# Attention scores as three 64-row passes on alternating halves of the array, in place of two passes on stacked operands

### What is the reference?

```python
def diff_attention(q1, q2, k1, k2, v, lam, bias_table):
    def block(i):                       # 128 queries; chunk-causal, chunks of 64
        def probs(qb, k):
            s = jnp.einsum('bqhd,bkhd->bhqk', qb, k).astype(jnp.float32) * scale + bias
            s = jnp.where(allowed, s, -jnp.inf)
            return jax.nn.softmax(s, axis=-1)
        p = probs(qb1, k1) - lam * probs(qb2, k2)
        return jnp.einsum('bhqk,bkhd->bqhd', p.astype(v.dtype), v)

def dsa_attention(q, k, v, iq, ik, iw, bias_table, k_sel):
    ...
        _, sel = lax.top_k(score, k_sel)
        s = jnp.einsum('bqhd,bqkhd->bhqk', qb, kg).astype(jnp.float32) * scale
        s = jnp.where(valid[:, None], s + bias, -jnp.inf)
        p = jax.nn.softmax(s, axis=-1)
    ...
```

### What was edited?

The stacked operands, the DMA copies of k's high parts and their waits are gone. Both heads' high parts of q and k lie in their own 64 partitions of one tile (q_high, k_high), the low parts replace q and k in place, and GpSimd splits with two 128-partition instructions per half in place of five (q) and four (k) on 64 partitions. The scores of a step take three passes (high*high, high*low, low*high) of 64 rows, and in each pass m = 0 and m = 1 follow one another, on rows 0 to 63 and 64 to 127, into their own banks. scores() now makes both units of a step, behind the bank waits of both, and attend() calls it once, behind the first two turns of the step in hand, where the first unit used to come ahead of them.

```diff
-    STACKS_AT = [[(w_raw_at + 4 * WIDTH, bias_at + ROW, bias_at + 2 * ROW),
...
+    HIGHS_AT = [[(w_raw_at + 4 * WIDTH, bias_at + ROW), (w_hi_at, w_hi_at + ROW)],
...
-            def copy_keys(ph, b):
-
-                _, k0, k1 = stacks[ph][b % 2]
-                sp.wait_ge(kh_made, ph * BLOCKS + b + 1)
-                sp.dma_start(k0[HEAD:P, :].bitcast(f32), k0[0:HEAD, :].bitcast(f32)).then_inc(kh_copied[b % 2], 16)
-                sp.dma_start(k1[0:HEAD, :].bitcast(f32), k1[HEAD:P, :].bitcast(f32)).then_inc(kh_copied[b % 2], 16)
...
             def split_q(ph, b, half):
 
                 c = slice(half * HALF, (half + 1) * HALF)
-                q1, k0, _ = stacks[ph][b % 2]
-                part = q_part[:, :] if b == 0 else k0[0:HEAD, c]
-                link(rounded(q1[HEAD:P, c], qT[HEAD:P, b, c]))
-                link(rest(q1[0:HEAD, c], qT[HEAD:P, b, c], q1[HEAD:P, c]))
-                link(rounded(part, qT[0:HEAD, b, c]))
-                link(rest(qT_r[HEAD:P, b, c], qT[0:HEAD, b, c], part))
-                ins = rounded(qT_r[0:HEAD, b, c], qT[0:HEAD, b, c])
+                qh, _ = highs[ph][b % 2]
+                link(rounded(qh[:, c], qT[:, b, c]))
+                ins = rest(qT_r[:, b, c], qT[:, b, c], qh[:, c])
                 if half == 1:
                     ins.then_inc(split, 1)
                     pool.wait_ge(split, ph * BLOCKS + b + 1)
             def split_k(ph, b, half):
 
                 c = slice(half * HALF, (half + 1) * HALF)
-                _, k0, k1 = stacks[ph][b % 2]
-                link(rounded(k0[0:HEAD, c], kT[0:HEAD, b, c]))
-                link(rounded(k1[HEAD:P, c], kT[HEAD:P, b, c]))
-                link(rest(kT_r[0:HEAD, b, c], kT[0:HEAD, b, c], k0[0:HEAD, c]))
-                ins = rest(kT_r[HEAD:P, b, c], kT[HEAD:P, b, c], k1[HEAD:P, c])
+                _, kh = highs[ph][b % 2]
+                link(rounded(kh[:, c], kT[:, b, c]))
+                ins = rest(kT_r[:, b, c], kT[:, b, c], kh[:, c])
                 if half == 1:
...
-            def scores(ph, s, m):
+            def scores(ph, s):
 
                 b, i = place_of(ph, s)
                 length = P * (i + 1)
-                u = (ph * STEPS + s) * 2 + m
-                if ph == 1 and bank_free[u] < 2 * STEPS or bank_free[u] < 0:
-
-                    end = score_bank[u] + (1 if length <= HALF else 2)
-                    pe.wait_ge(bank_moved, moved[(A_GROUPS, B_GROUPS)[ph][-1]] + end)
-                if bank_free[u] >= 0:
-                    pe.wait_ge(exp_done, bank_free[u] + 1)
-                rows = slice(HEAD * m, HEAD * m + HEAD)
-                if s % TILES == 0 and m == 0:
+                units = [(ph * STEPS + s) * 2 + m for m in range(2)]
+                for u in units:
+                    if ph == 1 and bank_free[u] < 2 * STEPS or bank_free[u] < 0:
+
+                        end = score_bank[u] + (1 if length <= HALF else 2)
+                        pe.wait_ge(bank_moved, moved[(A_GROUPS, B_GROUPS)[ph][-1]] + end)
+                    if bank_free[u] >= 0:
+                        pe.wait_ge(exp_done, bank_free[u] + 1)
+                if s % TILES == 0:
                     pe.wait_ge(kh_made, ph * BLOCKS + b + 1)
-                    pe.wait_ge(kh_copied[b % 2], 32 * (ph * BLOCKS // 2 + b // 2 + 1))
                     pe.wait_ge(split, ph * BLOCKS + b + 1)
-                q1, k0, k1 = stacks[ph][b % 2]
-                q, k = (qT_r[:, b, :], k0) if m == 0 else (q1, k1)
+                qh, kh = highs[ph][b % 2]
                 qt = slice(i * P, (i + 1) * P)
                 masked = ph == 1 and i >= SEL0
                 if masked:
                     pe.wait_ge(mask_made, TILES - SEL0)
                 for c in range(0, length, HALF):
                     w = min(HALF, length - c)
-                    o = score_of(u, c, c + w)
-                    pe.matmul(o, q[:, qt], k[:, c:c + w], start=True, stop=False)
                     near = max(c, length - BAND)
                     banded = masked and near < c + w
-                    ins = pe.matmul(o, q[rows, qt], kT_r[rows, b, c:c + w], start=False, stop=not banded)
+                    ks = slice(c, c + w)
+                    passes = ((qh[:, qt], kh[:, ks]), (qh[:, qt], kT_r[:, b, ks]), (qT_r[:, b, qt], kh[:, ks]))
+                    for n, (q, k) in enumerate(passes):
+                        for m in range(2):
+                            rows = slice(HEAD * m, HEAD * m + HEAD)
+                            ins = pe.matmul(score_of(units[m], c, c + w), q[rows, :], k[rows, :], start=n == 0,
+                                            stop=n == 2 and not banded)
+                            if n == 2 and c + w == length and not banded:
+                                ins.then_inc(s_ready, 1)
                     if banded:
                         mk = mask[:, score_off[i] + near:score_off[i] + c + w]
-                        ins = pe.matmul(score_of(u, near, c + w), identb[:, :], mk, start=False, stop=True)
-                ins.then_inc(s_ready, 1)
+                        for m in range(2):
+                            ins = pe.matmul(score_of(units[m], near, c + w), identb[:, :], mk, start=False,
+                                            stop=True)
+                            if c + w == length:
+                                ins.then_inc(s_ready, 1)
 
...
             def attend(ph):
 
                 lag = 1 if ph == 0 else 0
-                scores(ph, 0, 0)
-                scores(ph, 0, 1)
+                scores(ph, 0)
                 for s in range(STEPS + lag):
                     t = s - lag
                     qs = quads[ph, t] if t >= 0 else []
-                    if s + 1 < STEPS:
-                        scores(ph, s + 1, 0)
                     if t == 0:
                         pe.wait_ge(bank_moved, moved[(A_GROUPS, B_GROUPS)[ph][-1] + 1])
                     for quad in qs[0:2]:
                         turn(ph, t, quad)
                     if s + 1 < STEPS:
-                        scores(ph, s + 1, 1)
+                        scores(ph, s + 1)
                     for k, quad in enumerate(qs):
                         if 2 <= k + 1 < len(qs):
                             turn(ph, t, qs[k + 1])
```

More of the change, by code:

```diff
@@ L126, in build @@
     ROW = 4 * SEQ
-    STACKS_AT = [[(w_raw_at + 4 * WIDTH, bias_at + ROW, bias_at + 2 * ROW),
[L128 to L134, removed]
+    HIGHS_AT = [[(w_raw_at + 4 * WIDTH, bias_at + ROW), (w_hi_at, w_hi_at + ROW)],
+                [(w_raw_at + 4 * WIDTH, probs_x_at), (big_hi_at + 7 * ROW, big_lo_at + 7 * ROW)]]
+    highs = [[[place(f"{name}_{ph}_{b}", [P, SEQ], f32r, at=at)[0]
+               for name, at in zip(("q_high", "k_high"), HIGHS_AT[ph][b])]
+              for b in range(2)] for ph in range(2)]
     w_tail, _ = place("w_tail", [P, 2, WIDTH], f32, at=w_hi_at + 2 * ROW)
@@ L238, in build @@
         kh_made = sem("kh_made")
-        kh_copied = [sem(f"kh_copied{r}") for r in range(2)]
         split = sem("split")
@@ L400, in _ @@
                 load_chunk(n)
-            for b in range(BLOCKS):
-                copy_keys(0, b)
             sp.wait_ge(s_ready, units_before(0, BLOCKS - 1))
@@ L410, in _ @@
                 load_chunk(n)
-            copy_keys(1, 0)
             load_chunk(CHUNKS)
@@ L415, in _ @@
             load_chunk(CHUNKS + 2)
-            copy_keys(1, 1)
             for n in range(CHUNKS + 3, CHUNKS + 9):
                 load_chunk(n)
-            copy_keys(1, 2)
             for n in range(CHUNKS + 9, CHUNKS + 15):
                 load_chunk(n)
-            copy_keys(1, 3)
             load_chunk(CHUNKS + 15)
```

### Where does the old version spend its time?

The page is one execution under the profiler, slowest core; times in us unless marked ns, Lnnn a source line. Parts: engine busy times, 40 slices in busy tenths (PEclk is TensorE's granted clock), DMA queues, the critical chain, the costliest instruction groups (busy, mean ns, idle before and its releaser), DMA issues.

```text
span 879.3 us, 11664 instructions
## 1 busy us (share of the span) xinstructions
PE 844.3 (96%) x4041; PEld 652.1 (74%) x4041; DVE 644.1 (73%) x1465; ACT 311.7 (35%) x686; POOL 305.6 (35%) x370
## 2 busy tenths in 40 slices
PE   3999999999999998999999999999999999999996
PEld 2765788888885656666788888887787878778885
DVE  4517999999997788775699999996556565624443
ACT  7317412122225545453513131315444444512221
POOL 5210222222555373610325555547783700120000
PEclk9999999999996969585999999999999999999998
DMA  6114111111200000020111111110312000022221
GB/s 225 42 33 155 37 49 48 48 49 50 71 0 1 25 0 25 24 86 0 49 49 48 48 48 49 48 48 26 96 25 73 25 1 1 2 84 96 95 94 51
DMA packets 21466, 44.54 MB, mean 51 GB/s; under 512 B 3064, under 2 KB 5792, under 8 KB 21280
## 3 DMA queue, kind: packets, MB, share of 16 engines
q1 hardware_dynamic: 21408, 43.79, 16.7%
HBM read 33.04 MB, written 6.55 MB: 45 GB/s over the span
## 4 chain that ended last, share of the span: by engine, by line
PE 91%; DVE 3%; ACT 2%; issue 1%; DMA 1%; POOL 0%; SPq 0%; DVEq 0%; ACTq 0%
PE psum L859 44%; PE psum L962 12%; PE psum L1020 10%; PE psum L927 8%; PE psum L944 6%; PE psum L924 6%; PE psum L892 2%; PE psum L930 1%; PE psum L822 1%; DVE probs L1202 1%; ACT x_junk L627 1%; PE psum L1000 1%; DVE small L1150 1%; ACT probsT_B L724 1%; DMA xs<-in_x 1%
## 5 line engine op out<-in xcount | busy, mean ns | idle before, releaser
L475 POOL TENSOR_TENSOR w_lo<-w_raw,w_hi 128x512 fp32r<-128x512 f32 (+1 forms) x72 | 89.8, 1248 | 260.9 <-ACT w_hi L613 260.7
L1128 DVE MATCH_REPLACE8 score<-top,score 128x384 f32<-128x384 f32 (+2 forms) x192 | 165.8, 876 | 0.0
L1123 DVE MAX8 top<-score 128x8 f32<-128x384 f32 (+2 forms) x192 | 155.6, 879 | 1.1
L613 ACT ACTIVATE w_hi<-w_raw 128x512 fp32r<-128x512 f32 (+1 forms) x72 | 44.1, 613 | 273.8 <-PE psum L859 273.8
L859 PE MATMUL psum<-big_hi,w_hi 128*128 128x512 f32 (+1 forms) x304 | 119.0, 392 | 0.3 <-POOL w_lo L475 0.3
L859 PE MATMUL psum<-big_lo,w_hi 128*128 128x512 f32 (+1 forms) x304 | 118.5, 390 | 0.0
L859 PE MATMUL psum<-big_hi,w_lo 128*128 128x512 f32 (+1 forms) x304 | 118.3, 389 | 0.0
L859 PE MATMUL psum<-w_hi,big_hi 128*128 128x512 f32 x256 | 99.6, 389 | 0.0
L859 PE MATMUL psum<-w_lo,big_hi 128*128 128x512 f32 x256 | 99.6, 389 | 0.0
L859 PE MATMUL psum<-w_hi,big_lo 128*128 128x512 f32 x256 | 99.6, 389 | 0.0
L713 ACT ACTIVATE probs<-psum,small 128x384 f32<-128x384 f32 (+7 forms) x112 | 82.9, 741 | 43.9 <-DVE small L1169 43.1
(11 more groups left out here) (143 smaller groups left out, 1443.5 us busy)
## 6 DMA issues: line engine op xcount, KB each, us to landing
w_raw<-in_w_in SPq DMA_DIRECT2D x64, 256.0 KB, 2.6
xs<-in_x SPq DMA_DIRECT2D x8, 512.0 KB, 6.7
k_high_twice<-k_high_twice SPq DMA_DIRECT2D x16, 256.0 KB, 3.7
xres<-in_x SPq DMA_DIRECT2D x8, 512.0 KB, 3.7
out_y<-y_out SPq DMA_DIRECT2D x16, 256.0 KB, 2.1
w_tail<-in_w_out SPq DMA_DIRECT2D x10, 256.0 KB, 2.6
bias_scratch<-band SPq DMA_DIRECT2D x1, 2304.0 KB, 6.9
bias<-bias_scratch SPq DMA_DIRECT2D x12, 128.0 KB, 2.7
```

The source lines that it names most:

```text
L475: pool.tensor_tensor(w_lo[:, r, 0:cols], w_raw[:, r, 0:cols], w_hi[:, r, 0:cols].bitcast(f32), ALU.subtract).then_inc(w_lo_made, 1)
L613: act.activation(w_hi[:, n % SW, 0:cols], w_raw[:, n % SW, 0:cols], ACT.Copy).then_inc(w_hi_made, 1)
L1123: ins = dve.max(top8[:, i - SEL0, :], sc)
L1128: ins = dve.match_replace(sc, top8[:, i - SEL0, :], sc, TAKEN)
```

### What were the times without the change?

| | |
|---|---|
| time, median of 2 runs | 873.09 us (872.57 to 873.61) |
| profiled execution: time, span | 881.09 us, 879.3 us |
| PE busy, PE weight loads busy | 844.3 us (96%), 652.1 us (74%) |
| DVE, ACT, POOL busy | 644.1, 311.7, 305.6 us |
| chain that ended last, by engine | PE 91%, DVE 3%, ACT 2% |
| of it L927 and L924 (score passes) | 8% and 6% |
| phase 0, phase 1 | about 265 to 425 us, about 604 to 777 us |

### What happened to the run time?

New time over old: 1.0179, so slower.

The changed kernel takes 896.2 us, median of 11 runs; beside it the kernel before takes 882.2 us, median of 10. The ratio is 1.0179, 95% interval 1.0138 to 1.022: slower by 1.8%. All ratios here leave disturbed executions out, in which TensorE got a lower clock and the time was some per cent longer.

The account below looks back on a forecast made before the run. TensorE was taken to bound both attention phases. The sum was 873 us plus 30 for phase 0 and 5 for phase 1, rounded down to 905 us, 8 in 10 between 858 and 940.

Parts of the forecast that it names:

- The direction: Whole kernel: slower by over 2% at a chance of 0.6; within 2% 0.2, faster by over 2% 0.2.
- the main mechanism: Both phases: both units start together behind turns and exps, so softmax latency (2.5 to 3.8 us a phase 1 step) shows.
- The split over the phases: Phase 0 loses 25 to 35 us over four blocks, phase 1 loses 0 to 10 us; counted as 30 and 5.
- the term that was held for the small one: Phase 1: TensorE gain about eaten, as only weigh hides the softmax; 0 to 10 us lost, clock-lowering waits included.
- The gain on TensorE: Score passes: a 512-key chunk takes 0.8 to 1.0 us, not about 1.65; some 30 us off TensorE per phase.
- Its reason: Score passes: two start 0.41 us apart, most of it an exposed weight load; pairs share the array.
- the loop of a long step: Phase 0: combine, softmax, exp, scores and softmax again take 9.7 us a long step, 6.7 before; about 2 us lost each.
- combine itself: Phase 0, long-step loop: VectorE's combine was put at 2.25 us of the 9.7 us.
- The VectorE work from the scores to the next combine: Phase 0, long-step loop: far_min and soften again 1.6 us, invert and factor 0.7 us.
- the scores of 1024 keys: Phase 0, long-step loop: the scores were put at about 2.3 us of the 9.7 us.
- the scores wait for the exps that free their banks: Between long steps: units take two of five banks each, so next scores start only when exp of m = 1 is done.
- The strongest way to the other side: Both phases: dense pairs end phase 0's half clock, latency stays hidden, 15 to 20 us kept each, about 838 us.

### Why the kernel is slower, and where the prediction was right and wrong

**The main cause.** The change makes the two score units of a step (two heads, or the two softmaxes of one head) in one block. Before, one unit stood ahead of the transposes of the step in hand and one behind them, so TensorE had scores to make both while VectorE and ScalarE did the softmax of the next step and while the transposed probabilities were copied to SBUF; one block covers one of the two. That is the reading that fits the waits. In the second attention phase TensorE stands idle for 25 us where it stood idle for 3, and its busy time falls by only 8 us (170 to 161), as its mean granted clock fell too, from 1.00 to 0.93. On the chain of waits of that phase TensorE has 46 us less (166 to 120), and VectorE, ScalarE and gaps between engines have 59 us more (8 to 67): 13 us longer, 173 to 186 us, and with 2 us of the first phase that is the whole loss.

That the other engines' latency sets this phase is shown by leaving a piece of it out: without the minimum over the far keys, one VectorE step of 0.29 to 0.97 us per unit, the changed kernel took 869.3 us and the second phase 159 us in place of 186. The clock has a part of its own: with idle matmuls in TensorE's waits it rose to 0.98 and the phase fell to 180 us, so some 6 of the 13 us went with the clock and 7 stayed, an estimate, as the idle matmuls themselves take time. The place of the block moves the wait: with the block ahead of the transposes the kernel took 897.6 us, unchanged; the second phase fell by 5 us, the first rose by 5, and TensorE waited for ScalarE's copy instead, 14.4 us over 35 times. The order is not harmless without the new passes either: the kernel before with only its order changed to one block took 957 us, a ratio of 1.0845. But there TensorE was busy 226 of the 232 us of the second phase at a mean clock of 0.72, so that run shows a loss by the clock, and little of a latency that nothing covers.

**Slower by about 4% was forecast, 1.8% was measured.** The direction, the range of 858 to 940 us and the main mechanism, softmax latency no longer hidden and the TensorE gain eaten by it, were right. The split over the phases was wrong, and that the total came out so near is in part luck. The forecast added 30 us for the first phase and 5 for the second; measured were 2 and 13. So the direction was right by the term that was held for the small one. The 905 us were also counted from 873 us, the two runs at hand, and the same kernel took 882 us beside the changed one: 32 us were forecast and 14 measured.

**The gain on TensorE was right.** The forecast put a 512-key chunk of a step at 0.8 to 1.0 us in place of 1.65; it measures 0.89 in place of 1.68. It put the gain at some 30 us of TensorE per phase; in the first phase TensorE is busy 36 us less (155 to 119), in the second 8 us less, at the lower clock. Its reason was half of it. Of the 0.41 us between the starts of old passes, 0.18 us is a weight load that shows, not most of it, and it shows where a 128-row pass and a 64-row pass alternate. With only 64-row passes, also one unit at a time, matmuls of 512 columns start 0.23 us apart, and so do 128-row passes that follow one another, in the projection between the phases of the changed kernel:

```profile
500.03 0.39 PE L835 MATMUL psum<-big_hi,w_hi 128*128 128x512 f32 x1
500.26 0.39 PE L835 MATMUL psum<-big_lo,w_hi 128*128 128x512 f32 x1
```

The pair adds that two matmuls share that 0.23 us. The Trainium skill, TensorEngine Tiling (Array Packing), section Key Properties, says that a change of tiling mode drains the engine and that different tiles load weights and multiply in parallel. The trace agrees with both: 0.41 us between starts where modes alternate, 0.23 us where they don't, and two halves in one 0.23 us.

**The first phase was put at 25 to 35 us longer and measured 2 us.** The step that failed is the loop of a long step, put together from the combine of two softmaxes on VectorE, the softmax of the next unit, its exp, the next scores and the softmax again: 9.7 us in the forecast. In the second block of the changed kernel combine starts at these times (timeline, first phase):

```profile
311.93 0.62 DVE L1182 SCALAR_TENSOR_TENSOR probs<-probs,small 128x384 f32<-128x384 f32 x1
318.79 0.88 DVE L1182 SCALAR_TENSOR_TENSOR probs<-probs_x,small,probs 128x640 f32<-128x640 f32 x1
326.86 1.15 DVE L1182 SCALAR_TENSOR_TENSOR probs<-probs,small 128x896 f32<-128x896 f32 x1
333.54 1.28 DVE L1182 SCALAR_TENSOR_TENSOR probs<-probs_x,small,probs 128x1024 f32<-128x1024 f32 x1
```

That is 6.9, 8.1 and 6.7 us, 7.2 on average, against 6.7 before (20.0 us over the same three in the same block). The largest mis-sized term is combine itself: 2.25 us was taken from an instruction that GpSimd was holding up, and the same 896 keys take 1.15 us here. The forecast also took the longest loop for all three, and the combines over 384 and 640 keys take 0.62 and 0.88 us. The VectorE work from the scores to the next combine was put at 2.3 us and takes 1.4 to 1.7 us. One term erred the other way: the scores of 1024 keys take 2.9 us at the half clock that still reigns there, not 2.3. That the scores wait for the exps that free their banks was right: TensorE waits 23 us for exp in this phase, where it had waited 2.

**The second phase was put at 0 to 10 us longer and measured 13.** The mechanism was right: the TensorE gain is eaten by latency that shows. What was passed over with a phrase is the clock: 1.00 before, 0.93 after. Of the 13 us, 8 are lost in the first 40 us of the phase, at a clock of 0.83, and 6 in the three column blocks behind, at 0.95. With idle matmuls in TensorE's waits the clock of those first 40 us was 1.00 and they took 35; the whole phase took 180 us, the kernel still 894 us. So the clock makes the loss larger and is not the whole of it; its part without the idle matmuls was not settled.

**The strongest way to the other side** was that dense pairs would end the half clock of the first phase and both phases keep 15 to 20 us. Neither happened: the clock there went from 0.75 to 0.76, and while TensorE's busy time shrank from 155 to 119 us, the phase stayed as long, with VectorE waiting 59 us for scores in place of 26.

### What carries over to other kernels?

Before two independent pieces of TensorE work are joined into one so that they share the array, look at what each of them was hiding where it stood: here the two units stood where TensorE would have waited, and the join halved the time of the passes (1.68 to 0.89 us a chunk) and brought 21 us more of idle TensorE in one phase. A change that takes work from the engine on the chain is worth at most the distance to the next chain, so size the loop through the other engines, term by term, with durations from stretches that look like the stretch after the change. A duration taken where two engines hold each other up is no constant of the instruction.

### What did the runs show of the hardware beyond what was expected?

Combine, a VectorE instruction with two SBUF inputs, took about twice as long where a GpSimd instruction that reads SBUF was under way. From the timelines of the kernel before, the same 896 keys in the third block and, without splits, in the fourth:

```profile
359.00 2.62 POOL L483 TENSOR_TENSOR kT_r<-kT,k_high_twice 64x512 fp32r<-64x512 f32 x2
360.32 2.25 DVE L1202 SCALAR_TENSOR_TENSOR probs<-probs,small 128x896 f32<-128x896 f32 x1
...
400.98 1.15 DVE L1202 SCALAR_TENSOR_TENSOR probs<-probs,small 128x896 f32<-128x896 f32 x1
```

The first starts inside the GpSimd span; counted back 1.15 us from its end, 362.57, it did its work from 361.42 on, about when that span ends (361.62). The Trainium skill, SBUF — State Buffer, section Who interferes with whom, says that a VectorE instruction with two SBUF inputs contends with a GpSimd instruction that reads SBUF; the trace agrees, 2.25 us against 1.15. With GpSimd's splits made longer in the changed kernel, the combines over 384 keys that met one took 1.70 us in place of 0.62.

TensorE's clock does not follow its busy share alone. With the old passes in the order of the change TensorE was busy for 10.00 of 10 us, in one stretch after another, at a clock of 0.50 (the lower of its two levels, 1.2 GHz) in the second phase; the kernel before ran the same instructions, in its own order, at 1.00 through the whole second phase. The order alone does not decide it: with three 64-row passes in the order of the kernel before, one execution had a mean clock of 0.65 in the second phase, with TensorE busy 255 of 257 us, and another 0.948 over the whole kernel. What sets it is open.
